# Mixture-of-experts stage of a decoder layer: expert weights as plain float32 from twelve chunk buffers, 64 rows on two column halves of the array

**Trace summary.** The page is one execution under the profiler, slowest core; times in us unless marked ns, Lnnn a source line. Parts: engine busy times, 40 slices in busy tenths (PEclk is TensorE's granted clock), DMA queues, the critical chain, the costliest instruction groups (busy, mean ns, idle before and its releaser), DMA issues.

```text
span 1612.5 us, 21803 instructions
## 1 busy us (share of the span) xinstructions
PE 1401.8 (87%) x6285; PEld 994.3 (62%) x6286; DVE 1236.5 (77%) x1258; ACT 939.6 (58%) x865; POOL 292.9 (18%) x415
## 2 busy tenths in 40 slices
PE   5994867889979999999899999999988998999773
PEld 3773656644547666667676766676766676767450
DVE  0239554774479999999889999999888898898764
ACT  0003223511157888787677788778767776787522
POOL 5307888600300100010000100010000000000000
PEclk8997987769899999999999999999999999999885
DMA  9973563325469999999899999999988999899771
GB/s 352 368 253 111 180 229 132 86 104 219 151 234 336 394 395 402 399 396 393 320 380 396 400 389 401 399 395 393 404 323 320 393 406 363 321 403 395 274 247 37
DMA packets 126251, 503.67 MB, mean 312 GB/s; under 512 B 21146, under 2 KB 46315, under 8 KB 92322
## 3 DMA queue, kind: packets, MB, share of 16 engines
q1 hardware_dynamic: 105586, 459.80, 73.9%
q0 software_dynamic: 14624, 29.06, 5.3%
q10 hardware_dynamic: 5984, 14.11, 2.4%
HBM read 499.43 MB, written 30.96 MB: 329 GB/s over the span
## 4 chain that ended last, share of the span: by engine, by line
PE 45%; DVE 25%; issue 15%; ACT 8%; SPq 3%; ACTq 2%; DMA 1%; DVEq 1%; POOL 0%; POOLq 0%
PE psum L548 44%; DVE w_lo L1865 14%; ACT w_hi L1297 4%; ACT arena L1257 2%; SPq L398 2%; PE psum L551 2%; DMA arena<-in_w_in 1%; DVE arena L1888 1%; ACTq L1094 1%; DVE arena L1890 1%; DVE x_split L1920 1%; DVE arena L1364 1%; DVE arena L1393 1%; DVE arena L1894 1%; DVE y_part L1926 0%
## 5 line engine op out<-in xcount | busy, mean ns | idle before, releaser
L1865 DVE TENSOR_TENSOR w_lo<-arena,w_hi 128x2048 fp32r<-128x2048 f32 x352 | 795.5, 2288 | 106.1 <-ACT w_hi L1297 103.8
L1297 ACT ACTIVATE w_hi<-arena 128x2048 fp32r<-128x2048 f32 x344 | 653.0, 1914 | 235.7 <-PE psum L548 234.5
L548 PE MATMUL psum<-arena 128*128 128x64 f32 (+10 forms) x2210 | 468.8, 386 | 53.6 <-DMA arena<-in_w_in 17.7
L548 PE MATMUL psum<-w_hi,x_split 128*128 128x512 f32 x1628 | 442.4, 400 | 17.7 <-ACT w_hi L1249 7.2
L548 PE MATMUL psum<-w_lo,x_split 128*128 128x512 f32 x1408 | 401.8, 407 | 57.4 <-DVE w_lo L1865 52.1
L548 PEld LDWEIGHTS psum<-arena 128*128 128x128 f32 (+3 forms) x2210 | 299.5, 192 | 221.4 <-issue 168.8
L548 PEld LDWEIGHTS psum<-w_lo,x_split 128*128 128x128 f32 x1408 | 255.7, 190 | 169.8 <-DVE w_lo L1865 122.8
L548 PEld LDWEIGHTS psum<-w_hi,x_split 128*128 128x128 f32 x1628 | 306.6, 192 | 83.0 <-issue 11.4
L2108 POOL DMA_INDIRECT y_dram<-y_part,arena x31 | 37.4, 1205 | 983.4 <-DVE y_part L1926 711.2
L551 PE MATMUL psum<-arena 128*128 128x128 f32 (+4 forms) x581 | 92.8, 311 | 60.4 <-ACT arena L1131 32.6
L551 PEld LDWEIGHTS psum<-arena 128*128 128x128 f32 (+4 forms) x581 | 77.0, 163 | 79.7 <-issue 44.5
(11 more groups left out here) (240 smaller groups left out, 774.6 us busy)
## 6 DMA issues: line engine op xcount, KB each, us to landing
arena<-in_w_up SPq DMA_DIRECT2D x256, 1024.0 KB, 7.6
arena<-in_w_down SPq DMA_DIRECT2D x128, 1024.0 KB, 7.3
early<-in_pages SPq DMA_DIRECT2D x160, 128.0 KB, 2.6
arena<-in_w_in ACTq DMA_DIRECT2D x23, 512.0 KB, 7.4
y_dram<-arena SPq DMA_DIRECT2D x10, 512.0 KB, 7.5
arena<-in_pages POOLq DMA_DIRECT2D x32, 128.0 KB, 7.9
early<-in_pages POOLq DMA_DIRECT2D x32, 128.0 KB, 6.6
arena<-in_pages SPq DMA_DIRECT2D x32, 128.0 KB, 2.2
```

Of the source, the lines that this page charges most:

```text
L548: return TE.matmul(out, lhsT, rhs, start=start, stop=stop, skip_group_check=True)
L1297: SE.activation(w_hi[:, (8 + t) % 3], chunk_in[(8 + t) % 6], ACT.Copy).then_inc(hi_ready, 1)
L1865: VE.tensor_tensor(w_lo[:, at], chunk_in[buf], w_hi[:, at].bitcast(f32), SUB).then_inc(lo_ready, 1)
```

**Old kernel.**

| what | value |
|---|---|
| device time, median of 3 runs | 1616.57 us (1614.05 to 1629.34) |
| the profiled execution: span | 1612.5 us |
| TensorE (PE) busy | 1401.8 us, 87% |
| VectorE (DVE) busy | 1236.5 us, 77% |
| ScalarE (ACT) busy | 939.6 us, 58% |
| DMA | 503.67 MB, mean 312 GB/s |
| chain that ended last | PE 45%, DVE 25%, issue 15%, ACT 8% |

**Computes.**

```python
logits = jnp.dot(h2d.astype(jnp.float32), w_router.astype(jnp.float32)) + b_router
top_v, top_e = lax.top_k(logits, TOP_K)          # TOP_K = 4, 32 experts
gate = jax.nn.softmax(top_v, axis=-1)
...
def expert_block(args):                          # w_up[e] 1024 x 2048, w_down[e] 1024 x 1024
    xblk, e = args
    hu = jnp.dot(xblk, w_up[e]) + b_up[e]
    g = jnp.minimum(hu[:, 0::2], SWIGLU_LIMIT)
    u = jnp.clip(hu[:, 1::2], -SWIGLU_LIMIT, SWIGLU_LIMIT)
    act = (u + 1.0) * g * jax.nn.sigmoid(SWIGLU_ALPHA * g)
    return jnp.dot(act, w_down[e]) + b_down[e]
...
y = layer_norm(DEEPNORM_ALPHA * h + ffn + ple, ln2_g, ln2_b)
```

**Modification.** The weights are no longer split: TensorE reads each chunk as float32 straight from its buffer. The split buffers and everything that made them go; the space becomes six more chunk buffers, so that an expert's eight up chunks and four down chunks have a buffer each. A chunk buffer is loaded again once TensorE has read it. The rows of an expert go in groups of 64: one group takes 64 columns of the array, and the two halves of the weight columns (gate and up, or the two halves of the down result) are multiplied in turn on the lower and on the upper 64 columns. More than 64 rows take a second group over the same chunk. `w_up`'s columns are laid out on the host with all gate columns first. Eight transposes of a group replace sixteen. The first chunks are asked for earlier, and the end of the kernel (choices, last rows) is written in a new order.

```diff
-        w_hi = ctx.enter_context(nc.sbuf_tensor("w_hi", [128, 3, SLOT], f32r))
-        w_lo = ctx.enter_context(nc.sbuf_tensor("w_lo", [128, 3, SLOT], f32r))
-        x_split = ctx.enter_context(nc.sbuf_tensor("x_split", [128, 4, 8 * CAP], f32r))
+        early_part = ctx.enter_context(nc.sbuf_tensor("early", [128, 8 * SLOT], f32))
...
+        arena_slot = [arena[:, k * SLOT:(k + 1) * SLOT] for k in range(4)]
+        chunk_in = [early_slot(5), early_slot(6), early_slot(7), early_slot(4)] + arena_slot
+        chunk_in += [arena[:, R0:R0 + SLOT], arena[:, M0:M0 + SLOT], early_slot(0), early_slot(1)]
...
+            sp.wait_ge(states_out, 32)
+            full(sp, ("ple", 2, 1))
+            for k in range(4):
+                load_up(0, k)
...
+            for k in range(4, 8):
+                load_up(0, k)
...
+            load_down(0, 0)
             full(sp, ("plg", 2, 0))
-            weights(0, 5)
+            for c in range(1, 4):
+                load_down(0, c)
...
+            def next_up(i, e):
+                for k in range(KT):
+                    sp.wait_ge(up_used, i * 8 + (k - 7))
+                    load_up(e, k)
+            def next_down(i, e):
+                for c in range(4):
+                    sp.wait_ge(down_used, i * 4 + (c - 3))
+                    load_down(e, c)
...
+                next_up(i0 + 1, 1)
+                with sp.Fori(1, NE - 1) as e:
+                    next_up(i0 + e + 1, e + 1)
+                    next_down(i0 + e, e)
+                next_down(i0 + NE - 1, NE - 1)
...
+                    for k in ks:
+                        pe.wait_ge(w_here[k], i * 16 + 16)
+                        for g in range(groups):
+                            for b in range(2):
+                                for c in range(2):
+                                    last = mm(psum[half[c], 2 * g + b, :], x_sb[:, k, g * HALF:(g + 1) * HALF],
+                                              chunk_in[k][:, c * FF + b * 512:c * FF + b * 512 + 512], k == 0, k == KT - 1)
+                        last.then_inc(up_used, 1)
...
+                    for q in range(4):
+                        pe.wait_ge(w_here[8 + q], i * 16 + 16)
+                        for g in range(groups):
+                            for a in range(2):
+                                for c in range(2):
+                                    last = mm(psum[half[c], 4 + g, :], act_sb[:, 2 * q + a, g * HALF:(g + 1) * HALF],
+                                              chunk_in[8 + q][:, a * D + c * 512:a * D + c * 512 + 512], q == 0 and a == 0, q == 3 and a == 1)
...
+                        last.then_inc(down_used, 1)
...
-            def high(s, at, buf):
-                act.wait_ge(w_here[buf], s // 6 * 16 + 16)
-                act.wait_ge(chunk_used, s + 1)
-                SE.activation(w_hi[:, at], chunk_in[buf], ACT.Copy).then_inc(hi_ready, 1)
...
-            def low(ready, at, buf):
-                dve.wait_ge(hi_ready, ready + 1)
-                VE.tensor_tensor(w_lo[:, at], chunk_in[buf], w_hi[:, at].bitcast(f32), SUB).then_inc(lo_ready, 1)
```

**Forecast.** The DMA alone was to pace the expert stream: start near 455 us, 375 chunks in 983 to 1008 us, last landing near 1438 to 1463 us, plus a 50 us tail: 1488 to 1513 us, taken as 1506 us, range 1468 to 1548.

**Effect.** New time over old: 0.9343, so faster.

The changed kernel took 1515.13 us (1514.79 to 1516.21) against 1619.14 us for the kernel before: a ratio of 0.9343, 95% interval 0.9307 to 0.9379, so about 104 us less. The profiled execution of the changed kernel took 1514.79 us, with a span of 1513.1 us.

The account below looks back on a forecast made before the run.

Parts of the forecast that it names:

- TensorE drops off the path: Expert stream: an expert of up to 64 rows takes TensorE 24 us, its twelve chunks 32.3 us, so DMA sets the pace.
- The halves run side by side: Expert products: float32 matmuls alternated over the two column halves take 0.456 us each, against 0.91 us for a lone one.
- No relief in the steady part: Expert stream: removing about 25 us of VectorE splitting per expert brings no relief, as DMA alone sets the pace.
- Twelve buffers should absorb the large experts: Five experts over 64 rows: about 46 us of TensorE each; buffers holding 32 us of transfers absorb the 14 us excess.
- The stream can begin near 455 us: Start of the expert stream: it can begin near 455 us, with about nine chunks already in.
- 375 chunks in 983 to 1008 us: Expert stream: the other 375 chunks, 393 MB, take 1008 us at 390 GB/s or 983 us at 400.
- A tail of 50 us: After the last chunk lands (last product, last rows, choices, norm): 50 us with no splitting, now 73 us.
- The chunks already loaded when the stream begins, nine instead of six: Start of the expert stream: about nine chunks are already in near 455 us, instead of six.
- The way to be slower, a low clock on a TensorE with gaps: Expert stream: TensorE granted only the lower clock; at half speed 48 us per expert, kernel about 2260 us; slower 0.05.

**Why the prediction was right.**

Measured 1515.13 us, within the forecast 1468 to 1548 us and 9 us above the forecast 1506 us. The forecast went by this path: TensorE, on plain float32, gets faster than the transfers, the DMA alone paces the 32 experts, and the time is the start of their stream, plus 375 chunks, plus a tail.

The main cause: the stream of experts, 403 MB of weights, now runs at the pace of the DMA from its first chunk almost to its last (406 GB/s over 980 us, DMA share 1.00), and the five experts with more than 64 rows no longer stop it. The stalls of those five alone are half of the gain. With the rows beyond 64 of those experts left out, the old kernel fell from 1621.5 us (its time in that comparison) to 1572.28 us, and 30 steps, from one expert's result being sent off to the next, from 1022.4 to 970.4 us; the changed kernel did not gain from the same cut (0.9351 of the old time against 0.9343).

- **"TensorE drops off the path": right.** It was put at 24 us per usual expert against 32.3 us of transfers. With chunks at hand a step took 23.0 us (results sent at 512.04 and 535.07 us); in the stream a usual step takes 31.96 us, and TensorE waits for chunks that have not landed. With an eighth of the bytes left out, the step fell to 28.4 us and the kernel to 1420.41 us.
- **"The halves run side by side": right, and the change needs it.** 16 float32 matmuls took 7.09 us on the two halves in turn and 13.95 us on one half alone; with one half alone the kernel took 2115.49 us, far slower than the old one. So plain float32 by itself is no gain here. The Trainium skill, "TensorEngine Tiling (Array Packing)", section Key Properties, says that tiles operate independently and can multiply in parallel; the trace agrees, 0.44 against 0.87 us per matmul.
- **"No relief in the steady part": right.** A usual step went from 32.36 to 31.96 us, about 12 us over 30 steps. The 25 us of VectorE work taken out of each expert brought almost nothing in a usual step, because the transfers take nearly as long as the old chain of splitting did.
- **"Twelve buffers should absorb the large experts": right in the main.** They were put at 46 us of TensorE each; where two came in a row, a step took 45.9 us. Over the whole kernel they cost nothing measurable, within the 30 steps still about 6 us. With loads held to six chunks ahead instead of twelve, the usual step stayed at 32.0 us and the kernel took 1535.68 us: 20 us lost, 12 of them from the first large expert on, 8 in the first steps. So most of the absorbing comes from TensorE being faster than the DMA and catching up; depth gave the last part.
- **"The stream can begin near 455 us": the term that was mis-sized.** In the profile after, the loads resumed at 464.7 us, since the part ahead of the experts, which the change does not speed up, ran some 11 us later there: its landmark, the load of the token rows ahead of the output product, came at 359.1 us instead of 348.0. These 9.7 us are about the excess over the forecast. That part varies by itself: the old kernel with the large experts cut had the landmark at 359.4 us, variants of the changed one had it from 348.1 us on. Why it varies was not tested. The forecast took its 455 us from a trace of the old kernel with a span of 1612.5 us, near the lower end of that kernel's timed runs (1614.05 to 1629.34 us).
- **"375 chunks in 983 to 1008 us": right.** The last chunk was issued at 1460.0 us and landed 5.6 us later, at 1465.6 us: 1000.9 us after the loads resumed. The DMA was not the limit to the very end: the last loads waited again for TensorE to finish a large expert, and from 1440 to 1450 us the DMA moved only 211 and 90 GB/s.
- **"A tail of 50 us" behind the last landing: right in size, but by a guess.** It took 47 us (1465.6 to 1513.1). The forecast gave no working for it. From the 31st result to the end it was 65.9 us before and 49.9 us after; the reasons within the tail were read only from the traces and not tested.
- **The chunks already loaded when the stream begins, nine instead of six:** from the landmark to the first result it took 152.9 us instead of 176.2. Early loads carry most of that: with all twelve first chunks asked for only near 454 us, it took 172.2 us, and the way from the landmark to the end grew by 22.2 us.
- **The way to be slower, a low clock on a TensorE with gaps, did not come:** TensorE was idle 17% of the time from 600 to 1000 us, and the granted clock was 1.00.

The gain from the landmark, by the two profiles, is 23 us at the start, 71 us in the 30 steps and 16 us in the tail. Of the 71, about 46 are the large experts (52 before, 6 left after), 12 the shorter usual step, and 12 the first two steps, 23.0 and 29.0 us on chunks loaded ahead.

**What to carry to other kernels.**

When the compute of a loop takes about as long as its transfers, taking compute out of every turn brings little in the usual turn; look at the turns that are longer than usual, and at the first and the last one. If compute gets clearly faster than the transfers, a few long turns cost little, provided that enough buffers are loaded ahead to keep the DMA busy through most of them and the next turns can catch up. A small matrix product in float32 can be cheap enough if it fills both column halves; price it from a row of the trace that shows it in that very pattern.

**What the runs showed of the hardware.**

- A DMA share of 0.99 to 1.00 was by itself no sign that the DMA set the pace. The old kernel showed it too, at 391 GB/s, while its loads waited for VectorE to free buffers. Waits of the DMA queue of the old kernel, of the changed one, and of the changed one with loads held to six chunks ahead (total us, times, longest):

```profile
SPq L478 <- DVE w_lo L1865: 712.1, 288, 15.2
SPq L478 <- PE psum L548: 206.5, 32, 49.4
```

```profile
SPq L462 <- PE psum L541: 138.1, 42, 48.9
SPq L457 <- PE psum L541: 110.3, 56, 18.7
```

```profile
SPq L457 <- PE psum L558: 536.4, 249, 18.9
SPq L462 <- PE psum L558: 320.2, 125, 49.7
```

  These waits do not tell the cases apart: the queue waited 919 us in the old kernel and 248 in the changed one, but 857 with loads held to six ahead, where the usual step was still 32.0 us. Nor does the time from issue to landing of a 1,024 KB chunk alone: 7.3 to 7.6 us, 19 to 28 us, and 12.9 to 13.9 us with six ahead. What does tell them apart in these traces is who waits for a chunk: from 560 to 1540 us no engine of the old kernel did by the profile, while TensorE did in the other two, as here in the changed kernel from 600 to 720 us:

```profile
PE psum L541 <- DMA arena<-in_w_up: 14.0, 16, 1.8
```

- With loads queued up to twelve chunks ahead, one core held 406 GB/s for 980 us, and 419 in its best slice of 37.8 us; held to six chunks ahead, usual steps were no slower (32.0 us). The Trainium skill, "DMA: Bandwidth & Descriptors", section Bandwidth, gives 425 GB/s for a 16 MB load by a single core, and under "Where 436 GB/s comes from" says that for transfers between HBM and SBUF about 358 GB/s bind. The trace here stands near the first figure and does not bear out the second for this kernel on one core.
- A float32 matmul of 512 columns with 64 rows took 0.87 us alone in a long row and 0.44 us per matmul when the two halves took turns (13.95 against 7.09 us for 16): the overlap was nearly complete.
